# Sample-selection rounds inside the attention loop, level masks in the value reads, two value sequences read through the scalar queue

**Profiler page.** The page is one execution under the profiler, slowest core; times in us unless marked ns, Lnnn a source line. Parts: engine busy times, 40 slices in busy tenths (PEclk is TensorE's granted clock), DMA queues, the critical chain, the costliest instruction groups (busy, mean ns, idle before and its releaser), DMA issues.

```text
span 1642.7 us, 24248 instructions
## 1 busy us (share of the span) xinstructions
PE 1502.3 (91%) x8890; PEld 728.8 (44%) x8890; DVE 552.9 (34%) x1200; ACT 233.5 (14%) x498; POOL 137.1 (8%) x255
## 2 busy tenths in 40 slices
PE   4996999979897889899999999999999999999997
PEld 3664666557686668233333333332332333233233
DVE  2288766602633333222222222221221222222123
ACT  2112443300110012101010100100100100101002
POOL 5200341341210000000000000000000000000000
PEclk9998999999999779899999999999999999999999
DMA  8533444465102122999999999999999999999994
GB/s 269 205 117 130 155 154 154 142 166 160 52 3 104 45 69 79 419 417 419 416 419 417 416 419 417 418 419 416 419 419 416 419 418 416 419 417 418 418 416 169
DMA packets 111179, 483.66 MB, mean 294 GB/s; under 512 B 16038, under 2 KB 17678, under 8 KB 78345
## 3 DMA queue, kind: packets, MB, share of 16 engines
q1 hardware_dynamic: 97744, 450.58, 68.5%
q0 software_dynamic: 10816, 30.39, 6.1%
q10 hardware_dynamic: 2560, 1.92, 0.4%
HBM read 478.86 MB, written 4.08 MB: 294 GB/s over the span
## 4 chain that ended last, share of the span: by engine, by line
PE 45%; SPq 20%; DMA 18%; DVE 10%; issue 5%; ACT 1%; POOLq 1%; ACTq 0%; POOL 0%; DVEq 0%
PE bank L961 41%; DMA arena<-in_w_gate_up_dram 15%; SPq L469 11%; SPq L458 7%; PE bank L964 3%; SPq L462 2%; DMA arena<-in_w_down_dram 2%; DVE arena L1863 1%; DVE top L1862 1%; POOLq L579 1%; DVE arena L1936 1%; DMA arena<-in_cache_v_dram 1%; DVE arena L1823 0%; DVE arena L1913 0%; POOL arena L580 0%
## 5 line engine op out<-in xcount | busy, mean ns | idle before, releaser
L961 PE MATMUL bank<-arena 128*64 128x512 f32 (+12 forms) x7622 | 1359.7, 456 | 83.8 <-DMA arena<-in_w_gate_up_dram 26.0
L961 PEld LDWEIGHTS bank<-arena 128*64 128x64 f32 (+7 forms) x7622 | 612.7, 153 | 742.0 <-issue 487.3
L2309 DVE TENSOR_TENSOR arena<-arena,bank 128x528 f32<-128x528 f32 x132 | 84.1, 699 | 339.1 <-PE bank L961 339.1
L964 PE MATMUL bank<-ident,arena 128*128 128x128 f32 (+6 forms) x824 | 137.9, 291 | 41.8 <-DVE svT L1774 16.8
L964 PEld LDWEIGHTS bank<-ident,arena 128*128 128x128 f32 (+6 forms) x824 | 93.6, 144 | 145.7 <-issue 94.4
L916 ACT ACTIVATE arena<-bank 128x512 f32<-128x512 f32 x33 | 19.7, 597 | 599.4 <-PE bank L961 599.4
L2295 DVE TENSOR_SCALAR arena<-bank 128x512 f32<-128x512 f32 x32 | 22.1, 692 | 198.8 <-PE bank L961 198.8
L2290 DVE COPY arena<-bank 128x264 f32<-128x264 f32 x32 | 13.9, 433 | 162.7 <-PE bank L964 162.7
L933 ACT ACTIVATE arena<-bank 128x512 f32<-128x512 f32 x32 | 19.1, 597 | 208.6 <-PE bank L961 208.6
L580 POOL DMA_DIRECT2D arena<-in_cache_k_dram x64 | 34.5, 540 | 55.4 <-issue 55.4
L580 POOL DMA_DIRECT2D arena<-in_cache_v_dram x64 | 34.5, 540 | 48.5 <-issue 45.8
(11 more groups left out here) (319 smaller groups left out, 583.2 us busy)
## 6 DMA issues: line engine op xcount, KB each, us to landing
arena<-in_w_gate_up_dram SPq DMA_DIRECT2D x256, 1024.0 KB, 20.6
arena<-in_w_down_dram SPq DMA_DIRECT2D x128, 1024.0 KB, 24.8
arena<-in_w_in_dram SPq DMA_DIRECT2D x12, 2048.0 KB, 8.5
arena<-in_cache_k_dram POOLq DMA_DIRECT2D x64, 128.0 KB, 2.3
arena<-in_cache_v_dram POOLq DMA_DIRECT2D x64, 128.0 KB, 2.3
arena<-in_w_mem_kv_dram SPq DMA_DIRECT2D x2, 2048.0 KB, 9.8
arena<-in_cache_mem_k_dram POOLq DMA_DIRECT2D x8, 512.0 KB, 8.9
arena<-in_w_branch_dram SPq DMA_DIRECT2D x2, 2048.0 KB, 10.0
```

Source lines behind the costliest of these rows:

```text
L961: return pe.matmul(out, lhsT, rhs, start=start, stop=stop, **kw)
L964: return pe.transpose(out, in_, ident[0:m, 0:m])
L2309: ve.tensor_tensor(at, at, both(SPREAD_AT[c]), ALU.add).then_inc(S("y_added"), 1)
```

**Old kernel.**

| what | value |
|---|---|
| time, median of 3 runs | 1644.64 us (1643.57 to 1645.70) |
| the profiled execution, its own time / its span | 1644.36 us / 1642.7 us |
| TensorE (PE) busy | 1502.3 us, 91% |
| VectorE (DVE) busy | 552.9 us, 34% |
| ScalarE (ACT) busy | 233.5 us, 14% |
| GpSimd (POOL) busy | 137.1 us, 8% |
| mean granted TensorE clock | 0.972 of full speed |

**Reference program.**

```python
# branch B, prompt: index scores, top 64 keys per query, attention with the others masked
# branch B, sample: top 256 of 1025 index scores, attention over paged keys and values
sc = index_scores(qi, ki_all, wi)                 # [8, 1, 1025]
_, idx = lax.top_k(sc, 256)
ksel, vsel = cache_k[page_table...], cache_v[page_table...]   # 8 pages of 128 keys per sequence
o_d = sparse_attend(q, ksel, vsel, valid)
# branch C: 4 heads over 256 memory tokens
s = einsum('bthd,bmhd->bthm', qh, mk) * MEM_DH ** -0.5
o_m = einsum('bthm,bmhd->bthd', softmax(s), mv)
# branch A: gated delta rule in chunks of 64; its triangular solve is done by block levels
x = x + (sum_n sigmoid(gate_n) * (o_n @ w_branch[n])) @ w_out
x = x + moe(rms_norm(x))                          # 4 of 32 experts per token
```

**Patch.**

`EARLY_ROUNDS` goes from 15 to 8, and each of the first seven odd iterations of the attention loop gets two more half rounds behind the copy of the transposed weights. In the loop the scaling of iteration i+1 moves from before the normalisation of iteration i to behind it; for memory attention VectorE no longer scales the scores (the factor goes into `mkT`), it takes their maximum from PSUM, and ScalarE's exponential reads PSUM. The level masks are built by VectorE behind the fifth merge of the value reads (`b == 4`) instead of ahead of the selection. Units 18 and 21 (value sequences 2 and 5) are gathered by ScalarE's program instead of GpSimd's.

```diff
-        EARLY_ROUNDS = 15
+        EARLY_ROUNDS, EXTRA_ROUNDS = 8, 7
+        ACT_UNITS = (18, 21)
...
 # GpSimd
             for u, (kind, b) in enumerate(units):
+                if u in ACT_UNITS:
+                    continue
...
+                if u == 19:
+                    pool.wait_ge(S("att_o"), len(heads_it))
+                    link(pool.iota(xc_i[:, :], pattern=[[1, 64]], base=0, channel_multiplier=0))
...
+                    pool.sem_inc(S("iota_ready"), 1)
...
+            pool.wait_ge(S("level_ready"), 1)
             for l in range(6):
...
 # ScalarE
-                signal(act.activation(mkT[:, h, :], bank[h % 2][:, 0:256], ACT.Copy), "mkT_ready")
+                signal(act.activation(mkT[:, h, :], bank[h % 2][:, 0:256], ACT.Copy, scale=P ** -0.5), "mkT_ready")
...
+                if i < NMEM:
+                    if i >= 2:
+                        act.wait_ge(S("att_pT_ps"), i - 1)
+                    signal(act.activation(smx[:, i % 2, :], bank[4 + i % 2][:, 0:w], ACT.Exp, bias=nmx[:, i % 2:i % 2 + 1],
+                                          accum_out=sm[:, i % 2:i % 2 + 1]), "att_exp")
+                    return
...
+            def load_pages(u, some):
+                kind, b = units[u]
+                if some[0] == 0:
+                    wait_unit_used(act, u - 3)
+                for j in some:
+                    page = act.value_load(ptab[0:1, b * NPAGES + j:b * NPAGES + j + 1], min_val=0, max_val=NPOOL - 1)
+                    act.dma_start(kvbuf[u % 3][:, j * 256:(j + 1) * 256],
+                                  cache_v[0, bass.DynSlice(page, 1)].rearrange("o p h d -> (o p) (h d)")).then_inc(S("act_unit_loaded"), 16)
...
+            load_pages(18, range(0, 4))
             sample_values_out(0)
+            load_pages(18, range(4, 8))
...
             for b in range(1, NS):
                 sample_values_out(b)
                 gate_tanh(b)
+                if b in (2, 3):
+                    load_pages(21, range(4 * (b - 2), 4 * (b - 2) + 4))
...
 # VectorE
-            ve.wait_ge(S("consts_ready"), 1)
-            link(ve.tensor_copy(iota_slot[:, 0:SLOTS], slot_i[:, :]))
...
-            for l in range(6):
-                link(ve.tensor_scalar(lv_i[:, :], xc_i[:, :], l, None, ALU.logical_shift_right))
...
                 if kind == "mem":
-                    signal(ve.tensor_scalar(smx[:, i % 2, :], src, -P ** -0.5, None, ALU.mult), "att_scaled")
...
+                    if i >= 2:
+                        ve.wait_ge(S("att_exp"), i - 1)
+                    signal(ve.tensor_reduce(nmx[:, i % 2:i % 2 + 1], src, AX, ALU.max, negate=True), "att_nmax")
+                    return
...
             for i in range(len(heads_it)):
-                if i + 1 < len(heads_it):
-                    scale(i + 1)
...
                 norm(i)
-                if i % 2 == 0:
-                    link(ve.max(top8[0:8, :], sc8[0:8, :]))
-                else:
-                    link(ve.match_replace(sc8[0:8, :], top8[0:8, :], sc8[0:8, :], TAKEN))
+                if i + 1 < len(heads_it):
+                    scale(i + 1)
+                half_round()
                 ptout(i)
                 if i >= 4 and i % 2 == 0:
                     silu(i // 2 - 2)
                 if i >= 2 and i % 2 == 0:
                     taps(i // 2 - 1)
+                if i % 2 == 1 and i // 2 < EXTRA_ROUNDS:
+                    half_round()
+                    half_round()
...
             for b in range(NS):
                 if b:
                     qk_norm(b - 1)
                 merge(b)
+                if b == 4:
+                    level_masks()
```

More of the change, by code:

```diff
@@ L168, in program @@
         eps = sb("eps", 1)
-        xc_i, ec_i, lv_i, slot_i = (area(Z0 + 8192 + 64 * i, 64).bitcast(I32) for i in range(4))
+        xc_i, ec_i, lv_i, slot_i = (area(Z0 + 2560 + 64 * i, 64).bitcast(I32) for i in range(4))
         ptab = sb("ptab", 64, I32)
@@ L361, in wait_unit @@
             per = 16 * NPAGES
-            got = sum(32 if units[m][0][0] == "m" else per for m in range(n % 3, n + 1, 3))
+            if n in ACT_UNITS:
+                eng.wait_ge(S("act_unit_loaded"), per * (ACT_UNITS.index(n) + 1))
+                return
+            got = sum(32 if units[m][0][0] == "m" else per for m in range(n % 3, n + 1, 3) if m not in ACT_UNITS)
             eng.wait_ge(S(f"kv{n % 3}_loaded"), got)
@@ L385, in program @@
                    [("dsa", a, h) for a in range(2) for h in range(8)]
+        NMEM = 8
         def width(it):
@@ L560, in _ @@
             select(seq32t[0:32, :], ALU.is_ge, 3, [[4, 8]], -1, 0.0)
-            link(pool.iota(xc_i[:, :], pattern=[[1, 64]], base=0, channel_multiplier=0))
-            link(pool.iota(slot_i[:, :], pattern=[[1, 64]], base=0, channel_multiplier=0))
-            link(pool.iota(ec_i[:, :], pattern=[[0, 64]], base=0, channel_multiplier=1))
             pool.sem_inc(S("consts_ready"), 1)
@@ L582, in _ @@
                                        .rearrange("o p h d -> (o p) (h d)")).then_inc(done, 16)
+                if u == 19:
+                    pool.wait_ge(S("att_o"), len(heads_it))
+                    link(pool.iota(xc_i[:, :], pattern=[[1, 64]], base=0, channel_multiplier=0))
+                    link(pool.iota(slot_i[:, :], pattern=[[1, 64]], base=0, channel_multiplier=0))
+                    link(pool.iota(ec_i[:, :], pattern=[[0, 64]], base=0, channel_multiplier=1))
+                    pool.sem_inc(S("iota_ready"), 1)
                 if u == 2:
@@ L1131, in scores @@
                 kind, a, h = heads_it[i]
-                if i >= 2:
-                    pe.wait_ge(S("att_scaled"), i - 1)
+                if 2 <= i < NMEM + 2:
+                    pe.wait_ge(S("att_exp"), i - 1)
+                elif i >= 2:
+                    pe.wait_ge(S("att_scaled"), i - 2 - NMEM + 1)
                 out = bank[4 + i % 2][:, 0:width(heads_it[i])]
@@ L1824, in _ @@
                 signal(ve.tensor_scalar(biasP[:, a, :], biasP[:, a, :], -2.9e38, NEG, ALU.is_gt, ALU.mult), "ibias_ready")
-            ve.wait_ge(S("consts_ready"), 1)
-            link(ve.tensor_copy(iota_slot[:, 0:SLOTS], slot_i[:, :]))
[L1828 to L1832, removed]
-            for l in range(6):
-                link(ve.tensor_scalar(lv_i[:, :], xc_i[:, :], l, None, ALU.logical_shift_right))
-                link(ve.tensor_scalar(level[:, l * 64:(l + 1) * 64], lv_i[:, :], 1, None, ALU.is_equal))
-                link(ve.tensor_tensor(level[:, l * 64:(l + 1) * 64], level[:, l * 64:(l + 1) * 64], strict[:, :], ALU.mult))
             ve.wait_ge(S("proj_evac"), n_proj["mq"])
@@ L1873, in scale @@
                 ve.wait_ge(S("att_s"), i + 1)
-                if i >= 2:
-                    ve.wait_ge(S("att_pT_ps"), i - 1)
                 src = bank[4 + i % 2][:, 0:w]
                 if kind == "mem":
-                    signal(ve.tensor_scalar(smx[:, i % 2, :], src, -P ** -0.5, None, ALU.mult), "att_scaled")
-                else:
-                    signal(ve.scalar_tensor_tensor(out=smx[:, i % 2, 0:w], in0=src, scalar=-64 ** -0.5, in1=biasP[:, a, 0:w],
-                                                   op0=ALU.mult, op1=ALU.subtract), "att_scaled")
-                ve.wait_ge(S("att_scaled"), i + 1)
+                    if i >= 2:
+                        ve.wait_ge(S("att_exp"), i - 1)
+                    signal(ve.tensor_reduce(nmx[:, i % 2:i % 2 + 1], src, AX, ALU.max, negate=True), "att_nmax")
+                    return
+                ve.wait_ge(S("att_pT_ps"), i - 1)
+                signal(ve.scalar_tensor_tensor(out=smx[:, i % 2, 0:w], in0=src, scalar=-64 ** -0.5, in1=biasP[:, a, 0:w],
+                                               op0=ALU.mult, op1=ALU.subtract), "att_scaled")
+                ve.wait_ge(S("att_scaled"), i - NMEM + 1)
                 signal(ve.tensor_reduce(nmx[:, i % 2:i % 2 + 1], smx[:, i % 2, 0:w], AX, ALU.min), "att_nmax")
@@ L1913, in ptout, with half_round @@
                 signal(ve.tensor_copy(pts[:, i % 2, 0:w], bank[6][:, 0:w]), "att_pT")
+            halves = [0]
+            def half_round():
+                if halves[0] % 2 == 0:
+                    link(ve.max(top8[0:8, :], sc8[0:8, :]))
+                else:
+                    link(ve.match_replace(sc8[0:8, :], top8[0:8, :], sc8[0:8, :], TAKEN))
+                halves[0] += 1
             scale(0)
             for i in range(len(heads_it)):
-                if i + 1 < len(heads_it):
-                    scale(i + 1)
                 if i == SM_IT:
@@ L1978, in _ @@
             take_eight(2)
-            assert EARLY_ROUNDS + len(heads_it) // 2 + 5 == TOP_SAMPLE // 8
+            assert EARLY_ROUNDS + halves[0] // 2 + 5 == TOP_SAMPLE // 8 and halves[0] % 2 == 0
             signal(ve.tensor_scalar(sc8[0:8, :], sc8[0:8, :], -2.9e38, NEG, ALU.is_gt, ALU.mult), "bias8_ready")
@@ L2015, in qk_norm, with level_masks @@
```

(11 more changed lines are left out.)

**Predicted.** TensorE was taken to set the pace in the front part, before the expert loop, stopping in places for others. The terms -6.8 + 8.7 - 10.6 = -8.7 us gave 1636 us, range 1630 to 1642 us eight times in ten.

**Outcome.** About level: a run takes 0.3% less time than it did.

| | before | changed kernel |
|---|---|---|
| time, median of 10 runs each | 1644.81 us (1642.87 to 1648.31) | 1639.41 us (1637.47 to 1641.76) |
| ratio, 95% interval | | 0.997 (0.9959 to 0.998) |
| the profiled execution, its own time / its span | 1644.36 us / 1642.7 us | 1639.80 us / 1637.9 us |
| loop: first normalisation / last normalisation | 154.69 / 275.44 | 148.51 / 275.44 |
| value reads: first gate products of the stage / transposes behind it | 318.01 / 397.25 | 316.32 / 393.54 |

The changed kernel is 5.4 us faster by the medians; by the interval of the ratio it is 3.3 to 6.7 us. 8.7 us were forecast. The last two rows are read from the timelines, in us from the start of the span. They show where the difference arises in these two traces. The loop starts 6.18 us earlier and ends at the same moment.

What follows compares the result with a forecast made beforehand.

Steps and rivals of the forecast that it cites:

- The entry of the loop: Attention loop entry: with seven selection rounds and the level masks gone, TensorE no longer waits for VectorE; 6.8 us off.
- The loop: Attention loop: score reduction or scaling between normalisation and half round lengthens iterations; 3.6, 3.6 and 1.5, together 8.7 us back.
- The strongest rival: Attention loop: extra half-round pairs stand in the ring, costing 17.5 us more, near 1653 us; no own chance, slower overall 0.08.
- The value reads: Value reads: two sequences on the other queue clear 12.1 us of waits and slow products, less 1.5 us; 10.6 us off.

**Why the prediction was right or wrong.**

The time went the way that was forecast, by 5.4 instead of 8.7 us, and it lies in the forecast range of 1630 to 1642 us. Of the three terms one held, and two were mis-sized, in opposite directions. That the sum came out near the forecast is in part luck: in the two traces the three terms together come to 2.0 us, and the other 3.0 us arise at places that the prediction does not mention.

**The entry of the loop: held.** The forecast was that VectorE, with seven selection rounds fewer ahead of the loop and no masks to build, stops being what TensorE waits for, and that ScalarE's table load and exponential are the next limit, worth 6.8 us. The first normalisation started at 154.69 before and at 148.51 after, 6.2 us earlier. In the two traces of the kernel before it starts at 154.5 and 154.7, and in the four traces with the changed loop at 147.4 to 148.5. ScalarE is the next limit, as forecast: VectorE's first normalisation waits for the exponential that follows the table load.

**The loop: the mechanism was right, the size too large.** Each iteration goes through a ring, a chain of steps that has to end before the next iteration can go on: normalise, half round, copy, products, key transposes, exponential. The forecast put the score reduction, now between normalisation and half round, into this ring, and counted 8.7 us. From first to last normalisation the loop takes 126.9 us instead of 120.75, so it gives back 6.2 us, the whole of the earlier start in these two traces. With the scaling put back ahead of the normalisation, and the extra half rounds kept, it takes 120.7 us and the kernel 1634.3 us, 5.1 us less. That shows the place of the scaling to be the main cost: of the 7.2 us by which the loop grew behind its first iteration, it makes 5.9 us. The strongest rival, that the pairs of extra half rounds stand in the ring and cost 17.5 us, is wrong; at most about 1.3 us are left for them by these traces. By parts, the memory iterations gave back 1.6 us where 3.6 were counted. Seven of them grew by about 0.37 us each, and the first shrank by 1.0 us, since TensorE no longer came out of a stop of 7.5 us at its slow clock (granted 0.50 from 155 to 159 before, 1.00 from 149 to 152 after); the forecast had put a little of that gain into the entry. The narrow iterations (128 keys) gave back 1.9 us (1.5 counted), and the last eight 2.7 us in the seven turns up to the last normalisation (3.6 counted for eight).

**The value reads: the step that failed.** The forecast was 10.6 us: all 12.1 us of page waits and slow products gone, less 1.5 us where the last pages of sequence five (counted from zero) meet a weight load. The meeting was foreseen and its price was far off. In the changed kernel TensorE still stood 6.5 us for that sequence, and the products behind it took 3.9 us more at the granted clock of 0.50: 10.4 us, not 1.5. The stage went from 79.2 to 77.2 us in the two traces. With all pages put back on GpSimd the kernel took 1642.4 us, so moving two sequences to ScalarE's queue was worth 2 to 3 us, about the short waits that it was able to clear. With the load of the second branch's weights (2 MB) started after the seventh sequence instead, the stage took 66.8 us and the kernel 1630.6 us, 8.8 us less than the changed kernel. This shows the main cause of the small gain: pages and weights in flight together hold most of the time that the value reads lose, and the change left them together. For the kernel before this is likely but not shown: its weights were issued at 350.63, ahead of its own stop of 7.5 us, and no run moved them there.

No row stood behind the 1.5 us. In the trace the last of ScalarE's pages, issued about 2 us after the weights, took 13.1 us to land, where the median is 2.9 us, and sequence five needs all eight of its pages. The Trainium skill says, in DMA: Bandwidth & Descriptors, section "Issuing engines are not separate DMA queues", that transfers started by the scalar, sync or gpsimd engine "will ultimately run on the same 16 DMA engines and interleave with each other", and that starting them on several engines saves only the time to start them. The trace agrees. Before the change GpSimd issued a page every 1.14 us, so 9.1 us for the eight pages of a sequence, and TensorE needs 8.4 us for a sequence when it does not wait. With two sequences on the other queue the three short waits, 3.0 us together, went. The long wait, with the shared DMA engines at a share of 1.0 until 365, stayed.

**What makes up the 5.4 us.** By the runs 2 to 3 us are the two sequences on ScalarE's queue, and about as much is the loop with the level masks (the kernel with only these took 1642.4 us). In the changed kernel nothing waits for the level masks: they take 4.1 us of VectorE inside TensorE's wait. How much is the loop is open. Its last normalisation is 0 to 1.6 us earlier than before, and slow stretches of TensorE's clock, which fall differently from execution to execution, are of the same size: one of them, worth 1.7 us behind the loop, is in the first trace of the kernel before, not in its second, and again in one with the changed loop.

**What to carry to other kernels.**

When a wait ends on a transfer, look at what else is in flight before moving the issue to another queue: here the queue was worth 2 to 3 us, and starting a 2 MB load of weights 20 us later, behind the last pages, was worth 8.8 us on top. When work is moved off an entry into a loop, draw the loop's ring first (the chain of steps that each iteration must finish before the next) and keep everything that is not on it out of the stretch between its members; about 0.33 us in each of 22 turns came to 7.2 us here, more than the earlier start of 6.2 us. A load may be delayed only as far as its own need allows: with the same weights started one sequence later still, TensorE waited 3.3 us for them in the trace.

**What the runs showed of the hardware that was not expected.**

In these traces every long stop of TensorE for pages was paid for a second time, and the second price differed from execution to execution. After 6.5 us of waiting TensorE ran some 8 us at the granted clock of 0.50, its level of 1.2 GHz, and lost 3.9 us more. In the two traces of the kernel before, the stop of 7.5 us at the same place cost 1.7 us more in one and 4.5 us in the other (3.68, 1.24 and 7.88 us instead of 1.95, 0.71 and 5.61). With the scaling put back, a stop of 6.7 us cost 1.8 us more. A slow stretch also came where TensorE had not stopped: in one of the two traces of the kernel before at 282 to 286, and in one with the changed loop at 280 to 286, worth 1.7 us in each, while TensorE is listed as busy throughout. A difference of that size between two single traces says nothing about a change.
